# Expert sums of the last two tiles as a dense product with scattered gates, in a one-core encoder step

## Chip, cores and metric

One core of a Trainium2 chip runs one inference step of one layer. The metric is the device time of one execution in microseconds (us). The engines are PE (TensorE, matrix products), DVE (VectorE), ACT (ScalarE), POOL (GpSimd) and SP (SyncE, which only issues transfers here). Sixteen DMA engines move data for all of them.

## The reference, cut to what matters

576 tokens of width 2048 (64 of a sample, 512 of a prompt) go through a projection, chunked attention beside a state-space layer, an output mix with a layer norm (giving x1), and then a channel mixer called PEER, where the change lies:

```python
def _peer(x, wq, keys, u_tab, v_tab):
    q = jnp.einsum('td,de->te', x, wq).reshape(T, PEER_HEADS, 2, PEER_DHALF)
    s = jnp.einsum('thcd,hcnd->thcn', q, keys).astype(jnp.float32)
    v1, i1 = lax.top_k(s[:, :, 0], PEER_TOPK)
    v2, i2 = lax.top_k(s[:, :, 1], PEER_TOPK)
    cand = (v1[..., :, None] + v2[..., None, :]).reshape(T, PEER_HEADS, PEER_TOPK * PEER_TOPK)
    ...
    top_s, pos = lax.top_k(cand, PEER_TOPK)
    idx = jnp.take_along_axis(cidx, pos, axis=-1).reshape(T, PEER_HEADS * PEER_TOPK)
    g = jax.nn.softmax(top_s, axis=-1).reshape(T, PEER_HEADS * PEER_TOPK)
    ...
        a = jnp.einsum('td,tkd->tk', xt, u_tab[it])
        hid = (jax.nn.gelu(a.astype(jnp.float32), approximate=False) * gt).astype(xt.dtype)
        return jnp.einsum('tk,tkd->td', hid, v_tab[it])
```

Each token picks 8 x 16 = 128 of 16384 experts (the same expert may come from several heads). It takes the dot product of x1 with the chosen rows of table U, applies gelu and the gate, and sums the chosen rows of table V with these weights. Both tables have 16384 rows of 2048 floats (134 MB each). A second layer norm gives the output y.

## The kernel before, in words

**Tiles.** The tokens are cut into five tiles: tile 0 (128 prompt tokens), tile 1 (the 64 sample tokens, two choices to a step on 128 partitions), and tiles 2, 3 and 4 (128 prompt tokens each). Tiles 0 and 1 go through everything up to x1 first; the rest of the kernel for the other tokens then runs beside their expert work.

**Rows.** The expert work by gathering is a fixed list `ROWS` (L89) of 896 steps, in this order: U of tile 0 (128), U of tile 1 (64), V of tile 0 (128), V of tile 1 (64), U of tile 2 (128), V of tile 2, 3 and 4 (128 each). One step of this list is called a row below. For each row POOL issues an indirect DMA (`gather`, L592, issued at L612) that brings 128 table rows, one per token, 1 MB in all, into one of up to six slots; DVE (`one_row`, L1360) then multiplies and sums (U rows, L1377) or multiplies by a weight and adds to the sum (V rows, L1393). A gather waits until DVE has used the row that held its slot. DVE's program says by hand how many rows stand between which pieces of its other work (`rows(n)`, `rows_to(i)`).

**Dense U.** For tiles 3 and 4 the U side is not gathered: PE multiplies all 16384 rows of U by the 256 tokens, in 128 blocks of 128 experts (L1897 to L1903). SP loads a block of 1 MB (`experts_in`, L522) into one of four buffers as soon as PE is done with the block four earlier. ACT copies each product out (`products`, L868), SP stores two at a time in DRAM (`products_out`, L527). After the last block POOL fetches the 256 chosen values per token pair from DRAM, one indirect DMA of 128 values of 4 bytes for each step (`e_products`, L616, issued at L621), 32 steps ahead of the V rows of tiles 3 and 4; ACT applies gelu in chunks of 16 (`chunk`) and DVE multiplies by the gates (`weighted_chunk`).

**Order around the change.** DVE: attention with two rows a unit, `rows(55)` beside the mix slabs on PE, the layer norm `ln1` of tiles 2 to 4 with rows between, `rows(53)` beside the query slabs, then the choice of experts for tiles 2, 3 and 4: eight times `rows(5)` and one head (`head`, L1265: twenty sorting steps), then `decode` (L1276) with six more rows, each tile. After that it does rows only, with the `ln2` of each tile between, and ends on `ln2(4, 4)`. PE: mix slabs, transposes, query slabs (32 slabs of 16 matrix products with 384 columns, L1561), scores, dense U, and nothing afterwards. SP: all weight and table loads and the stores to DRAM scratch in one queue. Early in the kernel (64 to 230 us) SP stores tables of the state-space layer to DRAM in a loop over 32 pairs (`ca_store`, `gt_store`), and POOL and ACT wait for these stores to land before they use a buffer again.

Of the kernel before, what the change touches and what calls it, by code (L numbers as in the profile page):

```python
# [14 lines left out]
P = 128  # L15
# [31 lines left out]
NGU = 3  # L47
# [3 lines left out]
EC = 16  # L51
EAHEAD = 32
NE = 2 * KK
# [26 lines left out]
def slab_weight(n):  # L80
    for first, w, count in ((N_UA, W_U, 8), (N_VA, W_V, 8), (N_KA, W_K, 8), (N_QA, W_Q, 8), (N_MA, W_MIX, 16), (N_WA, W_WQ, 16), (N_VB, W_V, 8),
# [9 lines left out]
        + [("u", 2, s) for s in range(KK)] + [("v", 2, s) for s in range(KK)]  # L91
        + [("v", 3, s) for s in range(KK)] + [("v", 4, s) for s in range(KK)])
# [4 lines left out]
R_V3 = R_V2 + KK  # L97
R_V4 = R_V3 + KK
NR = len(ROWS)
SLOT_FROM = [0, 0, TOPK, TOPK, STEPS[0] + 6, R_U2 + 16]  # L100
# [53 lines left out]
def build(nc, a, o):  # L154
    ctx = ExitStack()
    with ctx:
# [111 lines left out]
        idxe = at(FO + 1920, NE).bitcast(U32)  # L268
# [20 lines left out]
        astg = [at(H2 + D + 2 * NSD * j, 2 * NSD).rearrange("p (u n) -> p u n", u=2) for j in range(2)]  # L289
        vstage = at(H4, D)  # L290
        x1f = [at(KO + 6144, D), at(H6, D), at(KO + 4096, D), at(WO, D), at(WO + D, D)]
# [15 lines left out]
        ascr = nc.dram_tensor("expert_scratch", [2 * P * EB * P, 1], F32).ap()  # L307
# [39 lines left out]
        e_got = [sem(f"e_got{j}") for j in range(4)]  # L347
# [8 lines left out]
        scaled, halved = sem("x1_scaled"), sem("even_sum_out")  # L356
# [15 lines left out]
        def _(sp):  # L372
# [44 lines left out]
            for g in range(GP):  # L417
# [104 lines left out]
            def experts_in(j):  # L522
                if j >= 4:
                    sp.wait_ge(ud_used, j - 3)
                sp.dma_start(ud[j % 4].rearrange("p k e -> p (k e)"), a["ut"][j]).then_inc(ud_in[j % 4], 16)

            def products_out(b):  # L527

                sp.wait_ge(a_out, 2 * b + 2)
                sp.dma_start(ascr.rearrange("(u p b n) o -> b p u (n o)", u=2, p=P, n=2 * P)[b], astg[b % 2]  # L530
                             ).then_inc(a_st[b % 2], 16)
# [9 lines left out]

            for j in range(EB):
# [3 lines left out]
                if j == EB - 12:  # L546
                    early_sums()
# [8 lines left out]
            for t in range(NT):  # L556
                t0, n = TILES[t]
                sp.wait_ge(y_ready, t + 1)
                sp.dma_start(o["y"][t0:t0 + n, :], x1f[t][0:n]).then_inc(outs, 16)
# [3 lines left out]
        def _(pool):  # L563
# [28 lines left out]
            def gather(i):  # L592
# [5 lines left out]
                elif s == 0 and kind == "u" or i == R_V3 or i == R_V4:  # L598
                    pool.wait_ge(idx_ready, PH + t)
# [17 lines left out]
            def e_products(e):  # L617
                q = e // EC
                if e % EC == 0 and q >= 4:
                    pool.wait_ge(act_ready, NACT + q - 3)  # L620
                pool.indirect_dma_start(  # L621
                    out=dots[:, 3 * KK + e:3 * KK + e + 1], out_offset=None, in_=ascr,
                    in_offset=bass.IndirectOffsetOnAxis(ap=idxe[:, e:e + 1], axis=0)).then_inc(e_got[q % 4], 16)
# [5 lines left out]
            for i in range(R_V3 - EAHEAD):  # L629
# [5 lines left out]
            pool.wait_ge(idx_ready, PH + NT - 1)  # L635
            for b in range(2):
                pool.wait_ge(a_st[b], 16 * EB // 4)
            for k in range(EAHEAD):
                gather(R_V3 - EAHEAD + k)
                e_products(k)  # L640
            for k in range(NE):
                gather(R_V3 + k)
                if EAHEAD + k < NE:
                    e_products(EAHEAD + k)

        @block.scalar
        def _(act):
# [202 lines left out]
            def gates(t):  # L850
                act.wait_ge(gx, t + 1)
                nc.scalar.activation(rowg[t], rowg[t], ACT.Exp).then_inc(ge, 1)

            def activated(k):
                t, lo, n = PARTS[k]
                act.wait_ge(dots_ready, k + 1)
                if k:
                    act.wait_ge(wts_ready, min(k, NGU))
# [1109 lines left out]
```

## Time and profile before

| | us |
|---|---|
| median of 3 runs | 3706.52 |
| lowest, highest of them | 3704.30, 3709.48 |
| profiled execution: span from the first to the last instruction | 3714.6 |
| what lies around the span in the profiled execution | not shown apart |
| PE busy, share of the span | 2464.5, 66% |
| DVE busy | 2764.5, 74% |
| POOL busy | 1237.7, 33% |
| ACT busy | 332.5, 9% |
| moved by DMA | 1332.4 MB, 359 GB/s on average |
| of it by POOL's queue (the gathers) | 945.2 MB |
| of it by SP's queue | 371.8 MB |

Busy times of an engine add up its instructions; the span is one execution on the slowest core, which is the only one. The span of the profiled execution is 8.1 us above the median of the runs.

### The profile page before, as it was taken

Reading aid. Unit: us, or ns where it says so; the run is one execution under the profiler, and the core shown is the slowest. Engines: PE = TensorE matmul, PEld = TensorE weight load, DVE = VectorE, ACT = ScalarE, POOL = GpSimd, SP = SyncE. Lnnn points to the kernel's source line nnn. Section 1 sums busy time; section 2 is a strip of 40 time slices with the busy share of each in tenths; the row PEclk is TensorE's granted clock in tenths of the full one; section 3 lists DMA queues with packets and bytes.
Section 4 is the critical chain, followed back from the end, with each engine's and each line's share of the span. In section 5 each row is a group of like instructions: output and inputs, shape, how many; then the busy total and the mean of one; then the engine's idle time right before and its main releaser. Section 6 shows DMA issues by size and latency. Waiting matters only on the chain.

```text
span 3714.6 us, 30313 instructions
## 1 busy us (share of the span) xinstructions
PE 2464.5 (66%) x11208; PEld 1898.9 (51%) x11208; DVE 2764.5 (74%) x3210; ACT 332.5 (9%) x832; POOL 1237.7 (33%) x1273
## 2 busy tenths in 40 slices
PE   7798799987965776969989999999978000000000
PEld 7687689544733454545577878777767000000000
DVE  5331220979989997787789889985557999999988
ACT  1212211000002221001010000000000000000000
POOL 2420000122123332222222223222222577777772
PEclk9899899998986667989999999999999555555555
DMA  8774355898999999989999999999999999999998
GB/s 248 223 230 124 136 189 187 272 391 331 353 391 344 410 409 383 422 358 397 422 422 423 423 423 423 423 418 423 423 384 410 409 400 408 409 410 383 393 373 350
DMA packets 296882, 1332.41 MB, mean 359 GB/s; under 512 B 69728, under 2 KB 135808, under 8 KB 145312
## 3 DMA queue, kind: packets, MB, share of 16 engines
q0 software_dynamic: 138624, 945.22, 63.1%
q1 hardware_dynamic: 125376, 371.83, 27.1%
q10 hardware_dynamic: 32736, 13.44, 1.4%
q8 instruction: 89, 1.46, 0.2%
q14 instruction: 57, 0.47, 0.0%
HBM read 1282.60 MB, written 57.20 MB: 361 GB/s over the span
## 4 chain that ended last, share of the span: by engine, by line
PE 34%; DMA 25%; DVE 19%; POOL 9%; issue 9%; ACT 1%; SPq 1%; ACTq 1%; DVEq 0%; POOLq 0%
PE low L1561 18%; DMA arena<-in_ut 16%; PE low L1902 10%; DVE arena L1377 6%; POOL arena L612 5%; POOL arena L621 5%; DVE acc L1393 4%; DMA arena<-in_peer_v,arena 3%; DMA arena<-in_w 2%; DMA arena<-in_peer_u,arena 2%; PE low L1635 1%; PE acc L1635 1%; DMA arena<-y_scratch_b 1%; DVE low L1393 1%; DVE arena L1195 1%
## 5 line engine op out<-in xcount | busy, mean ns | idle before, releaser
L1393 DVE SCALAR_TENSOR_TENSOR acc<-arena,acc 128x2048 f32<-128x2048 f32 x443 | 1042.9, 2354 | 266.1 <-DMA arena<-in_peer_v,arena 229.1
L1561 PE MATMUL low<-arena 128*128 128x192 f32 (+1 forms) x4096 | 1063.2, 419 | 102.1 <-DMA arena<-in_w 76.8
L1902 PE MATMUL low<-arena 128*128 128x256 f32 x4096 | 908.8, 383 | 103.3 <-DMA arena<-in_ut 103.2
L1561 PEld LDWEIGHTS low<-arena 128*128 128x128 f32 x4096 | 736.0, 195 | 378.4 <-DMA arena<-in_w 74.4
L1902 PEld LDWEIGHTS low<-arena 128*128 128x128 f32 x4096 | 781.3, 192 | 230.6 <-DMA arena<-in_ut 109.8
L612 POOL DMA_INDIRECT arena<-in_peer_v,arena x576 | 573.4, 995 | 909.2 <-DVE acc L1393 740.9
L1377 DVE SCALAR_TENSOR_TENSOR arena<-arena,acc 128x2048 f32<-128x2048 f32 x320 | 725.0, 2285 | 118.4 <-DMA arena<-in_peer_u,arena 110.9
L612 POOL DMA_INDIRECT arena<-in_peer_u,arena x320 | 320.0, 1000 | 1197.3 <-DVE arena L1377 862.4
L1393 DVE SCALAR_TENSOR_TENSOR low<-arena,low 128x2048 f32<-128x2048 f32 x126 | 296.6, 2354 | 29.6 <-issue 13.6
L621 POOL DMA_INDIRECT arena<-expert_scratch,arena x256 | 260.7, 1018 | 79.2 <-issue 79.2
L873 ACT COPY arena<-low 128x256 f32<-128x256 f32 x128 | 47.6, 372 | 957.5 <-DMA expert_scratch<-arena 635.3
L1687 PE MATMUL low<-arena 128*128 128x128 f32 x320 | 78.9, 403 | 72.3 <-DVE arena L1204 65.2
L1687 PEld LDWEIGHTS low<-arena 128*128 128x128 f32 x320 | 62.8, 283 | 121.1 <-DVE arena L1204 114.0
L1259 DVE MAX8 arena<-arena 128x8 f32<-128x128 f32 (+1 forms) x120 | 40.5, 338 | 97.8 <-ACT arena L847 94.8
L1195 DVE CUSTOM_DVE_ANT_0 arena<-acc,arena 128x128 f32<-128x128 f32 (+1 forms) x24 | 10.6, 447 | 114.4 <-PE acc L1665 78.5
L670 ACT COPY arena<-low 128x384 f32<-128x384 f32 (+1 forms) x80 | 34.3, 430 | 620.4 <-PE low L1561 598.5
L1109 DVE TENSOR_TENSOR arena<-arena 128x256 f32<-128x256 f32 x32 | 15.5, 484 | 99.1 <-PE acc L1608 98.6
L1240 DVE SCALAR_TENSOR_TENSOR arena<-arena,acc 128x2048 f32<-128x2048 f32 x2 | 4.6, 2289 | 98.3 <-PE acc L1748 98.3
L1671 PE MATMUL low<-arena 64*128 64x256 f32 (+2 forms) x96 | 66.8, 797 | 13.6 <-DVE arena L1195 9.6
L1713 PE MATMUL low<-arena 128*64 128x128 f32 x320 | 73.3, 388 | 0.0
L865 ACT ACTIVATE arena<-arena 128x16 f32<-128x16 f32 x16 | 3.5, 216 | 682.2 <-DMA arena<-expert_scratch,arena 391.6
L581 POOL TENSOR_TENSOR arena<-arena 128x288 f32<-128x288 f32 x32 | 22.6, 705 | 112.2 <-DMA c_scratch<-arena 83.1
(274 smaller groups left out, 1688.0 us busy)
## 6 DMA issues: line engine op xcount, KB each, us to landing
arena<-in_w SPq DMA_DIRECT2D x128, 1024.0 KB
arena<-in_ut SPq DMA_DIRECT2D x128, 1024.0 KB
expert_scratch<-arena SPq DMA_DIRECT2D x64, 256.0 KB
arena<-in_peer_v,arena POOLq DMA_INDIRECT x576
arena<-toeplitz_scratch SPq DMA_DIRECT2D x64, 128.0 KB, 4.1
arena<-c_scratch SPq DMA_DIRECT2D x64, 128.0 KB, 4.7
bias_scratch<-distance_scratch SPq DMA_DIRECT2D x1, 5120.0 KB, 23.2
x_scratch<-arena ACTq DMA_DIRECT2D x5, 1024.0 KB
```

The source lines that it names most:

```text
L612: pool.indirect_dma_start(out=slot[j], out_offset=None, in_=a["peer_" + kind], in_offset=bass.IndirectOffsetOnAxis(ap=idx[:, t * KK + s:t ...
L621: pool.indirect_dma_start(out=dots[:, 3 * KK + e:3 * KK + e + 1], out_offset=None, in_=ascr, in_offset=bass.IndirectOffsetOnAxis(ap=idxe[: ...
L873: nc.scalar.copy(astg[j // 2 % 2].rearrange("p u (i t) -> p i u t", i=2)[:, j % 2], L[j % 4][:, 0:NSD].rearrange("p (u t) -> p u t", u=2)) ...
L1195: nc.vector.tensor_tensor_reduce(S[0:rows, 0:keys], src, bias, -1.0, HIGHEST, ALU.add, ALU.min, accum_out=stat[0:rows, 0:1]).then_inc(mn_r ...
L1377: stt(slot[j], slot[j], 1.0, acc[:, :], ALU.mult, ALU.mult, accum_out=dots[:, t * KK + s:t * KK + s + 1]).then_inc(used, 1)
L1393: stt(held, slot[j], wv_, held, ALU.mult, ALU.add).then_inc(used, 1)
L1561: ins = mm(L[n % 2][:, 0:width], wring[n % 2][:, k, :], rhs(k), start=k == 0, stop=k == KT - 1)
L1635: ins = mm(d, CAy[g % 8][hf(g2), r, :], Hs[hf(g2), r, g, 0:width], start=False, stop=r == 1)
L1671: ins = mm(L[u % 2][:, 0:n], qB[hf(hh), m, P * (j - 1):P * j], kT[hf(hh), m, TS:TS + n], start=True, stop=True)
L1687: ins = mm(L[2][:, P * k:P * k + P], S[:, P * k:P * k + P], dg, start=True, stop=True)
L1713: ins = mm(d, vs, PT[:, P * k:P * k + P], start=k == 0, stop=k == j)
L1902: ins = mm(L[j % 4][:, 0:NSD], ud[j % 4][:, k, :], lane(catB, k)[:, P:NB], start=k == 0, stop=k == KT - 1)
```

## The change

Tiles 3 and 4 get their V sums from a dense product too. `ROWS` loses the V rows of tiles 3 and 4 and has 640 steps. In their place:

- A table of gates in DRAM, one float per expert and token (16.8 MB), is set to zero early in the kernel by 16 stores of 1 MB on SP's queue, one in each of the first 16 rounds of the loop over pairs.
- The choice of experts is made for tile 3, then 4, then 2, with 3, 2 and 2 rows beside each head. The gates of tiles 3 and 4 are summed over equal experts on DVE (`merge`, 128 small operations a tile), then POOL writes them into the table with 256 indirect DMAs of 128 floats (`put_gates`), three after each gather from row 348 on; after every 16 of them POOL waits until they have landed.
- ACT applies gelu to all dense U products as it takes them from PSUM.
- After the dense U stage PE runs a second dense stage: for each of 128 blocks, SP loads 128 rows of V (1 MB) and, in two transfers of 128 KB, the block of gelu values and the block of gates; DVE multiplies these two (`gated_block`), and PE multiplies the result with V into two PSUM tiles of 128 x 2048, in 8 matrix products of 512 columns. DVE gives the first four blocks free at row 450 and spreads the last 190 rows over the blocks. The last four blocks are run by output part, so that `ln2` of tile 3 can begin before PE is done.
- 24 rows fewer stand beside the mix slabs and 24 fewer beside the query slabs; attention keeps two rows a unit.
- U rows of tile 2 multiply by x1 in SBUF instead of a copy in PSUM, and its V rows sum in place there.

The core of the diff:

```diff
-        + [("u", 2, s) for s in range(KK)] + [("v", 2, s) for s in range(KK)]
-        + [("v", 3, s) for s in range(KK)] + [("v", 4, s) for s in range(KK)])
+        + [("u", 2, s) for s in range(KK)] + [("v", 2, s) for s in range(KK)])
...
+CHOSEN = [0, 1, 3, 4, 2]
+R_PUT = [348, 374]
+PUTS = 3
+R_S = 450
...
+                if g == 0:
+                    sp.wait_ge(zero_gates, 1)
+                if g < NZERO // ZPART:
+                    sp.dma_start(gate_scr.rearrange("(p k n) o -> p k (n o)", p=P, n=ZCOL)[:, ZPART * g:ZPART * g + ZPART],
+                                 zG.unsqueeze(1).to_broadcast([P, ZPART, ZCOL])).then_inc(gates_zeroed, 16)
...
+            def block_in(j):
+                if j >= 4:
+                    sp.wait_ge(ud_used, EB + j - 3)
+                sp.dma_start(Wd[j % 4], ascr[j]).then_inc(blk_got[j % 4], 16)
+                sp.dma_start(Gd[j % 4], gate_blk[j]).then_inc(blk_got[j % 4], 16)
...
-            for b in range(EB // 2 - 2, EB // 2):
-                products_out(b)
-            sp.wait_ge(ud_used, EB)
+            for k in range(NT_D):
+                sp.wait_ge(put[k], 16 * KK)
+            for b in range(2):
+                sp.wait_ge(a_st[b], 16 * 2)
+            for j in range(4):
+                block_in(j)
+            for k in range(2):
+                experts_in(EB + 2 * k)
+                products_out(EB // 2 - 2 + k)
+                experts_in(EB + 2 * k + 1)
             for t in (3, 4):
                 sp.dma_start(x1f[t], x1scr[t]).then_inc(late_in, 16)
+            for b in range(2):
+                sp.wait_ge(a_st[b], 16 * EB // 4)
+            for j in range(4, EB):
+                experts_in(EB + j)
+                block_in(j)
+                if j == 8:
+                    early_sums()
...
-            def e_products(e):
+            def put_gates(e):
+                t = e // KK
+                if e % KK == 0:
+                    pool.wait_ge(merged, t + 1)
+                    pool.wait_ge(gates_zeroed, 16 * (NZERO // ZPART))
+                elif e % TOPK == 0:
+                    pool.wait_ge(put[t], 16 * (e % KK))
                 pool.indirect_dma_start(
+                    out=gate_scr, out_offset=bass.IndirectOffsetOnAxis(ap=idxe[:, e:e + 1], axis=0),
+                    in_=rowg[NGU + t][:, e % KK:e % KK + 1], in_offset=None).then_inc(put[t], 16)
...
-                    nc.scalar.copy(astg[j // 2 % 2].rearrange("p u (i t) -> p i u t", i=2)[:, j % 2],
-                                   L[j % 4][:, 0:NSD].rearrange("p (u t) -> p u t", u=2)).then_inc(a_out, 1)
+                    nc.scalar.activation(astg[j // 2 % 2][:, j % 2, :], L[j % 4][:, 0:NSD], ACT.Gelu
+                                         ).then_inc(a_out, 1)
...
+            def merge(t, lo, hi_):
+                w_ = wts[:, t * KK:(t + 1) * KK]
+                for s in range(lo, hi_):
+                    link(stt(same, eid[t], eid[t][:, s:s + 1], w_, ALU.is_equal, ALU.mult,
+                             accum_out=rowg[t][:, s:s + 1]))
...
+            def gated_block(j):
+                dve.wait_ge(blk_got[j % 4], 32 * (j // 4 + 1))
+                tt(Wd[j % 4], Wd[j % 4], Gd[j % 4], ALU.mult).then_inc(w_ready, 1)
...
-            rows(55)
+            rows(31)
             for t in range(NGA, NT):
                 ln1(t, x1s[t], x1s[t], lngB, lnbB, low, rows)
                 rows(2)
-            rows(53)
+            rows(29)
...
             for h in range(PH):
-                rows(5)
+                rows(3)
+                head(3, h)
+            decode(3, rows)
+            for h in range(PH):
+                rows(2)
+                head(4, h)
+                if h == 2:
+                    gate(3)
+                if h >= 3:
+                    merge(3, KK * (h - 3) // 5, KK * (h - 2) // 5)
+            decode(4, rows)
...
+            rows_to(R_S)
+            for j in range(4):
+                gated_block(j)
+            for j in range(4, EB):
+                rows_to(min(NR, R_S + (NR - R_S) * (j - 3) // (EB - 8)))
+                gated_block(j)
...
+            pe.wait_ge(a_out, EB)
+            for j in range(EB):
+                pe.wait_ge(ud_in[j % 4], 16 * ((EB + j) // 4 + 1))
+                pe.wait_ge(w_ready, j + 1)
+                if j < EB - 4:
+                    for t in range(NT_D):
+                        for c in range(4):
+                            ins = y_mm(j, t, c)
+                    ins.then_inc(ud_used, 1)
+            for t in range(NT_D):
+                for c in range(4):
+                    for j in range(EB - 4, EB):
+                        ins = y_mm(j, t, c)
+                    ins.then_inc(y_part, 1)
```

## Rows read from the trace of the kernel before

**Rows 1.** The page's chain that ended last: shares of the span by engine.
```profile
PE 34%; DMA 25%; DVE 19%; POOL 9%; issue 9%; ACT 1%; SPq 1%; ACTq 1%; DVEq 0%; POOLq 0%
```
**Rows 2.** Windows by stage: PE, PEld, DVE, ACT, POOL busy; clock, DMA share, GB/s.
```profile
1448.00:1689.00 241.00, 190.03 (x608) 116.08 (x608) 185.84 (x95) 18.21 (x34) 67.41 (x66) 0.88 0.95 387
1689.00:1868.00 179.00, 177.03 (x608) 107.89 (x608) 135.71 (x60) 14.09 (x27) 53.61 (x58) 1.00 1.01 419
1868.00:2395.00 527.00, 480.98 (x2175) 415.61 (x2175) 467.72 (x812) 27.11 (x70) 133.61 (x132) 0.97 1.02 423
2395.00:2880.00 485.00, 427.72 (x1924) 365.71 (x1922) 321.11 (x256) 27.39 (x68) 122.32 (x119) 0.97 1.01 411
2880.00:3714.60 834.60, 0.20 (x1) 0.00 (x0) 764.25 (x357) 19.92 (x31) 563.85 (x561) 0.50 0.99 393
```
**Rows 3.** Group of the page: dense U on PE, with its idle time.
```profile
L1902 PE MATMUL low<-arena 128*128 128x256 f32 x4096 | 908.8, 383 | 103.3 <-DMA arena<-in_ut 103.2
```
**Rows 4.** Timeline of ACT: copies of two slabs, then of dense U blocks five apart.
```profile
1608.21 0.48 ACT L670 COPY arena<-low 128x384 f32<-128x384 f32 x1 [9.84 <-PE low L1561]
1618.53 0.48 ACT L670 COPY arena<-low 128x384 f32<-128x384 f32 x1 [9.84 <-PE low L1561]
...
1891.45 0.37 ACT L873 COPY arena<-low 128x256 f32<-128x256 f32 x1 [22.73 <-PE low L1902]
...
1925.98 0.37 ACT L873 COPY arena<-low 128x256 f32<-128x256 f32 x1 [6.54 <-PE low L1902]
```
**Rows 5.** Chain in order of time, dense U: start, us, what (x32 is one block).
```profile
2189.40 23.05 DMA arena<-in_ut
...
2212.49 7.19 PE low L1902 x32
```
**Rows 6.** Windows of the V rows alone (L1393) in the last three stages.
```profile
1868.00:2395.00 527.00, 110.03 (x47) 0.97 1.02 423
2395.00:2880.00 485.00, 169.74 (x73) 0.97 1.01 411
2880.00:3714.60 834.60, 720.14 (x307) 0.50 0.99 393
```
**Rows 7.** Windows of the U rows alone (L1377): two instructions a row.
```profile
1868.00:2395.00 527.00, 187.11 (x167) 0.97 1.02 423
2395.00:2880.00 485.00, 102.20 (x90) 0.97 1.01 411
```
**Rows 8.** Timeline of DVE: V rows in a run, and two with a 4-byte gather between.
```profile
2889.39 56.45 DVE L1393 SCALAR_TENSOR_TENSOR acc<-arena,acc 128x2048 f32<-128x2048 f32 x23 [0.21 <-DVE arena L1432]
...
3199.08 2.35 DVE L1393 SCALAR_TENSOR_TENSOR low<-arena,low 128x2048 f32<-128x2048 f32 x1 [0.21 <-issue]
3201.64 2.36 DVE L1393 SCALAR_TENSOR_TENSOR acc<-arena,acc 128x2048 f32<-128x2048 f32 x1 [0.21 <-issue]
```
**Rows 9.** Timeline of DVE: first and last sorting step of one head.
```profile
1872.05 0.29 DVE L1259 MAX8 arena<-arena 128x8 f32<-128x128 f32 x1
...
1878.46 0.42 DVE L1263 FIND_INDEX8 arena<-arena 128x8 uint32<-128x256 f32 x1
```
**Rows 10.** Timeline of POOL: a 4-byte gather and the next row gather.
```profile
2930.67 0.95 POOL L621 DMA_INDIRECT arena<-expert_scratch,arena  x1 [0.30 <-issue]
2931.93 0.94 POOL L612 DMA_INDIRECT arena<-in_peer_v,arena  x1 [0.31 <-issue]
```
**Rows 11.** Timeline: the last row on DVE and the store of the last output.
```profile
3697.50 2.36 DVE L1393 SCALAR_TENSOR_TENSOR low<-arena,low 128x2048 f32<-128x2048 f32 x1
...
3710.31 0.33 SPq L559 DMA_DIRECT2D out_y<-arena  x1
```
**Rows 12.** Windows of the early loop over pairs, columns as in rows 2.
```profile
64.00:110.00 46.00, 33.47 (x256) 26.95 (x254) 13.27 (x27) 8.90 (x31) 14.76 (x21) 0.83 0.96 278
110.00:165.00 55.00, 45.75 (x360) 39.07 (x357) 17.68 (x36) 11.11 (x39) 28.17 (x39) 0.86 0.68 211
```
**Rows 13.** Waits between 60 and 240 us: total, times, longest.
```profile
POOL arena L581 <- DMA c_scratch<-arena: 83.1, 9, 26.3
```

More of the change, by code:

```diff
@@ L267, in build @@
         dots, wts = (at(FO + 640 + 640 * i, 640) for i in range(2))
-        idxe = at(FO + 1920, NE).bitcast(U32)
+        eid = {t: dots[:, t * KK:(t + 1) * KK] for t in range(NGU, NT)}
+        idxe = at(FO + 1920, NT_D * KK).bitcast(U32)
+        same = at(FO + 3556, KK)
         sh2 = at(FO + 2176, 256)
@@ L346, in build @@
         used = sem("row_used")
-        e_got = [sem(f"e_got{j}") for j in range(4)]
+        zero_gates, gates_zeroed, merged = sem("zero_gates"), sem("gates_zeroed"), sem("gates_merged")
+        put = [sem(f"gates_put{k}") for k in range(NT_D)]
+        blk_got = [sem(f"blk_got{j}") for j in range(4)]
+        w_ready, y_part = sem("w_ready"), sem("y_part")
         dots_ready, act_ready, wts_ready = sem("dots_ready"), sem("act_ready"), sem("wts_ready")
@@ L627, in sum_store @@
                 pool.dma_start(vscr[k], vstage).then_inc(v_stored, 16)
-            for i in range(R_V3 - EAHEAD):
+            at_put = 0
+            for i in range(NR):
                 gather(i)
@@ L634, in _ @@
                     sum_store(1)
[L635 to L644, printed above, removed]
+                for _ in range(PUTS):
+                    if at_put < NT_D * KK and i >= R_PUT[at_put // KK]:
+                        put_gates(at_put)
+                        at_put += 1
         @block.scalar
@@ L1383, in one_row @@
                 wv_ = wts[:, t * KK + s:t * KK + s + 1]
-                two = t >= NGU
-                held = low[:, :] if two and s % 2 else acc[:, :]
-                if two and not s:
-                    dve.wait_ge(scaled, t - NGU + 1)
-                    stt(held, slot[j], wv_, x1f[t], ALU.mult, ALU.add).then_inc(used, 1)
-                elif s < (2 if two else 1):
+                held = x1f[2] if t == 2 else acc[:, :]
+                if s == 0 and t < 2:
                     ts_(held, slot[j], wv_, None, ALU.mult).then_inc(used, 1)
                 else:
-                    dve.wait_ge(used, i - 1 if two else i)
+                    dve.wait_ge(used, i)
                     stt(held, slot[j], wv_, held, ALU.mult, ALU.add).then_inc(used, 1)
@@ L1422, in ln2 @@
                 for c in range(4):
[L1423 removed]
+                    part = slice(512 * c, 512 * c + 512)
+                    if t >= NGU:
+                        dve.wait_ge(y_part, 4 * (t - NGU) + c + 1)
+                        link(stt(y[:, part], y[:, part], ALPHA, Yd[t - NGU][:, part], ALU.mult, ALU.add))
+                    ins = nc.vector.bn_stats(bns[0:n, c, :], y[:, part])
                 link(ins)
@@ L1519, in _ @@
+            decode(4, rows)
+            for h in range(PH):
+                rows(2)
                 head(2, h)
+                if h == 2:
+                    gate(4)
+                if h >= 3:
+                    merge(4, KK * (h - 3) // 5, KK * (h - 2) // 5)
             decode(2, rows)
-            rows_to(R_U2 + 4)
-            dve.wait_ge(score_out, 5)
-            for t in (3, 4):
-                for h in range(PH):
-                    rows(5)
-                    head(t, h)
-                decode(t, rows)
@@ L1549, in _ @@
             rows_to(NR)
+            dve.wait_ge(used, NR)
+            ln2(2, 2, nothing)
+            dve.wait_ge(late_in, 32)
+            ln2(3, 3, nothing)
             ln2(4, 4, nothing)
```

191 lines of the change are left out of this document (82 added, 109 removed).

## Prediction

> **What bounds the kernel now.** I read the chain that ended last first. It names no single engine: PE has 34%, DMA 25%, DVE 19% [rows 1], so the share of busy time decides nothing and the kernel has to be read by stages [rows 2]. The reader should see three kinds of stage there. Up to 1868 us PE leads: in the query slabs it is busy 177.0 of 179.0 us. From 1868 to 2880 us, the dense U stage, the DMA engines are full (share 1.01 to 1.02, 411 to 423 GB/s) and PE is nearly so. From 2880 us on PE does nothing, DVE is busy 764.3 of 834.6 us, and DMA is again at 0.99.
>
> Then I asked what a dense block costs. Five blocks in a run are copied out 34.53 us apart, 6.91 us each [rows 4]; that is 16 x 256 = 4096 columns, 1.69 ns a column, and the slabs (10.32 us for 16 x 384 columns [rows 4]) give 1.68. So 128 blocks need at least 884 us at the granted clock of 0.97 to 1.00 [rows 2], the upper of its two levels, 2.4 GHz. The dense U stage takes 1012 us; PE lacks loads for 103.2 us of it [rows 3], and the rest is the start. The chain shows why: a load is issued when the block four earlier is done, lands 23.05 us later, and then come 7.19 us of products [rows 5]. With about three blocks (1.18 MB each with the stored products) in the queue, the loads get some 3.5 MB in 23 us, 154 GB/s; the rest of the 423 goes to the row gathers.
>
> Last, the rows. Between 1868 and 2880 us DVE does 120 V rows [rows 6] and 257 / 2 U rows [rows 7], 249 in all. From 2880 on it does 307 V rows, at 2.45 us in a run and 2.56 with a 4-byte gather between [rows 8].
>
> **The change, part by part.** The sum is made against the profiled span, 3714.6 us; what lies around that span is not shown, and the span is 8.1 us above the median of the runs, so I carry over the difference.
>
> *Removed:* the whole stretch from 2880 on, 834.6 us [rows 2], with 256 rows of 1.05 MB and 256 small gathers. A row's transfer is its 1.05 MB at 423 GB/s, 2.5 us.
>
> *Zero stores.* 16.8 MB at 423 GB/s are 40 us of DMA time, put on SP's queue between the table stores for which POOL already waits 83.1 us [rows 13]. In the first part of that loop the DMA share is 0.96, in the second 0.68, which leaves 18 of 55 us free [rows 12]. So some 20 us do not fit, and stores queue behind them: plus 25 us. Bounds: 0 (POOL's four buffers hide it) and 50 (all of it and some latency).
>
> *Rows beside mix and query slabs.* PE bounds both [rows 2], so 48 rows fewer gain nothing (0 to minus 10). They are not saved either: what stood under PE's work there, 120 us of transfers, must now be moved in the full stages below.
>
> *First dense stage.* DVE now has, from 1868 on: tile 3, 8 x (3 rows of 2.45 + a head of 6.8 to 7.0 [rows 9]) = 115 us and a decode with six wide operations of a row's size and six rows, 30 us; tiles 4 and 2 each 8 x (2 x 2.45 + 7.0) = 95, 30 for the decode, and 128 merges. A merge is not in the trace; by the 0.29 us of a 128 x 128 operation [rows 9] I estimate 0.45 with its accumulated result (0.3 to 0.5), 58 us a tile. That is 145 + 183 + 183 = 511 us, row 360 at 2379 us. Rows are scarce in this time, so PE runs near 6.9 us a block and has some 72 blocks done. Then the puts bind: POOL issues one indirect DMA every 1.25 us [rows 10], so a row with three puts costs 5.0 us; of 256 puts some 54 are out by then, the other 202 take 67 rows, 337 us, and each of their 12 waits for landing holds up the next gather for about one row and its latency, 4 us (estimate from the 2.5 us above), 50 us. That is gather 433 at 2766; the last 20 rows to row 450 at about 3 us: **2826 us**. PE's last 56 blocks at 6.9 to 7.6 us end between 2765 and 2805. So DVE's row 450, not PE, starts the second stage: **2830**. Bounds: 2770 (the waits for landing cost nothing, PE alone decides) and 2880 (nothing gained).
>
> In the Trainium skill, the page "DMA: Bandwidth & Descriptors", section "Specifications", has transfers below 512 B done as read-modify-write. The only 4-byte transfers in the trace are reads, which lengthen a row by 0.11 us [rows 8]; if writes cost twice that, the sum would be 28 us longer at most.
>
> *Second dense stage.* Its block is again 4096 columns: 6.9 us on PE. It loads 1.05 + 0.26 MB, and 190 rows over 120 blocks add 1.58 x 1.05 MB: 2.97 MB, 7.0 us at 423 GB/s. So PE and DMA are both full, with four buffers between them. Low end: 6.9 us. High end: the loop of [rows 5] as it is, 23.05 us grown with the bytes to 25.6, 0.4 us for DVE's product of 256 columns (as the 0.42 of [rows 9]), one row in front of it on DVE on average (1.5 to 2.5) and 6.9 on PE, over four blocks: 8.6 us. I take 7.3: rows here are limited by DVE's order (1.58 a block against 1.9 in the first stage), which is nearer to the low end. With four first blocks at 6.9: 28 + 124 x 7.3 = **933 us** (883 to 1094). Queued behind DVE's wait for a block are the next rows, and behind these POOL's next gathers; PE waits for DVE.
>
> *Transfers and norms inside it.* The x1 and sum loads and two stores (7 MB, 17 us), and `ln2` of tiles 0 and 1, which holds DVE for some 12 us each while its products are due: plus 25 (0 to 45).
>
> *Tail.* After PE's last block one tile's sum, norm and store remain; the 17.1 us after the last row now [rows 11], less the row itself: 15.
>
> Sum: 2830 + 933 + 25 + 15 = 3803, and 25 for the zeros, 3828: 113 more than 3714.6. From the median: **3820 us**, 3% slower. The change takes 268 MB of gathers away and puts 184 MB back, but it adds 883 us of PE work in series behind the first 884, where PE was idle before.
>
> **Rivals.**
> *Both dense stages run at PE's pace.* The loads get what they need whenever rows are waiting for DVE, and row 450 comes before the last U block: 2770 + 883 + 15 = 3668, 12 for the zeros, 3680, or 3672 from the median, 1% faster. For it: total traffic falls, and a block's 7.0 us of DMA is only just above 6.9. It decides as soon as a set of loads lands within three blocks, 20.7 us, of its issue. Against it: a smaller set takes 23.05 us now [rows 5]. The page named above, in its section "Queues, rings and completion order", has each DMA engine take its queues in turn, packet by packet. By that the loads would have half of 423 GB/s and a set 6.2 us, and this rival would hold; the 154 GB/s behind [rows 5] speak against equal turns. Chance 0.17.
> *Loads starve.* The loop stays as slow as in [rows 5]: 8.6 us a block, 161 us more, 3980. For it: two more loads in each set, and DVE's order behind them. Against it: fewer rows compete. Chance 0.12.
> *No net change:* a mixture of the first and the forecast, within 0.2%. Chance 0.05. That the change fails to remove the rows can be left out: the list of rows has 640 entries.
>
> **How the numbers follow.** The forecast, slower by 1 to 6%, has 0.66. About 0.2% is what a measurement of this kernel can tell from no change. Faster: 0.17; within: 0.05; slower: 0.66 + 0.12 = 0.78. The range goes from 3690 (most of the first rival lies below, and the mixtures above) to 3920 (a block at 8.1 us): outside are some 0.10 below and 0.10 above.
>
> **What would show it.** In the changed profile: the first block of the second stage near 2850 us (with the zeros), well after the last U block, with PE waiting for DVE; POOL's puts in steps of 1.25 us with gaps after every 16; the DMA share at 1.0 in the second stage, and PE waiting there for V loads or for DVE, 7 to 7.6 us a block; the loop over pairs some 25 us longer. A second stage at 6.9 us a block that starts before 2800, or a start of the kernel without delay, would prove the sum wrong.

## The result and the profile after

The changed kernel takes 3887.18 us against 3705.41 for the kernel before (medians of four runs each): ratio 1.0492, 95% interval 1.0476 to 1.0509. One of its four runs was slow, 4252.78 us at a mean granted clock of 0.774 instead of 0.91, and the ratio leaves it out. The profiled span is 3885.4 us, 170.8 more than the 3714.6 before; the forecast was 113 more. The side was right, and the time lies inside the range; the miss, 57 us on the span, is 77 us at the seam between the two dense stages, less 20 behind it.

The chain that ended last, by engine, as in [rows 1]: DMA has lost its share, DVE has gained.

```profile
PE 39%; DVE 27%; DMA 17%; POOL 9%; issue 5%; SPq 1%; ACT 1%; ACTq 0%; DVEq 0%; POOLq 0%
```

The page's groups for both dense stages, the puts and DVE's product of a block (count, busy us and mean ns, idle before and its releaser). L1937 answers to [rows 3]: 7.5 us of waits for loads instead of 103.2.

```profile
L1937 PE MATMUL low<-arena 128*128 128x256 f32 x4096 | 886.4, 380 | 7.5 <-DMA arena<-in_ut 7.5
...
L1943 PE MATMUL acc<-arena 128*128 128x512 f32 x1024 | 473.4, 606 | 189.5 <-DVE arena L1382 189.5
...
L672 POOL DMA_INDIRECT gate_scratch<-arena x256 | 295.0, 1153 | 132.9 <-issue 73.8
...
L1382 DVE TENSOR_TENSOR arena<-arena 128x256 f32<-128x256 f32 x128 | 53.9, 423 | 401.8 <-DMA arena<-gate_scratch 401.4
```

Windows of the changed kernel, columns as in [rows 2]: two of the early loop (they answer to [rows 12]), then the choice of experts, the V rows of tile 1, the U rows of tile 2 with puts, the last rows before the second stage, the second stage, the tail.

```profile
64.00:110.00 46.00, 31.33 (x231) 25.62 (x229) 10.01 (x24) 6.90 (x23) 8.61 (x12) 0.79 1.02 321
110.00:165.00 55.00, 36.84 (x256) 30.03 (x256) 14.03 (x26) 9.30 (x34) 20.83 (x29) 0.69 1.03 373
1903.00:2410.00 507.00, 507.00 (x2341) 445.98 (x2341) 466.45 (x1255) 36.66 (x82) 136.12 (x125) 1.00 0.88 332
2410.00:2522.00 112.00, 112.00 (x521) 98.59 (x520) 43.47 (x22) 6.14 (x16) 72.95 (x76) 1.00 0.94 345
2522.00:2872.00 350.00, 267.10 (x1238) 234.80 (x1236) 119.34 (x101) 14.98 (x39) 261.60 (x200) 0.89 0.77 273
2872.00:2931.60 59.60, 0.00 (x1) 0.03 (x1) 39.58 (x36) 0.26 (x1) 38.13 (x23) 0.50 1.01 408
2931.60:3874.00 942.40, 895.44 (x2048) 392.00 (x2048) 526.47 (x427) 2.71 (x6) 354.87 (x185) 0.98 0.98 394
3874.00:3885.40 11.40, 0.04 (x1) 0.00 (x0) 6.51 (x6) 0.29 (x1) 0.00 (x0) 0.61 0.22 92
```

PE's timeline at the seam and near the end of the second stage: start, us, idle before and its releaser.

```profile
1902.74 886.36 PE L1937 MATMUL low<-arena 128*128 128x256 f32 x4096 [7.49 <-DMA arena<-in_ut]
2931.60 6.74 PE L1943 MATMUL acc<-arena 128*128 128x512 f32 x8 [142.50 <-DVE arena L1382]
...
3843.58 16.72 PE L1943 MATMUL acc<-arena 128*128 128x512 f32 x32 [6.10 <-DVE arena L1382]
```

The reader is to see four things. In the early loop DMA is now full where it had room, and PE gets less done. The first dense stage runs without a gap, 1902.74 to 2789.1 us. Then PE stands still for 142.5 us, its granted clock at 0.50, the lower level; DMA is not full while the puts go (0.77). The second stage, once begun, has DMA at 0.98: 911.98 us from its first block to its last four, over 124 blocks, is 7.35 us each.

What PE waits for is the first product on DVE, which stands behind row 450 and behind SP's wait for the last put, issued at 2871.9 us. So POOL was read next. The first two lines are the puts (L672), the other two the row gathers (L660), each in the windows of V rows and of U rows.

```profile
2410.00:2522.00 112.00, 55.34 (x57) 1.00 0.94 345
2522.00:2872.00 350.00, 187.21 (x149) 0.89 0.77 273
...
2410.00:2522.00 112.00, 17.60 (x19) 1.00 0.94 345
2522.00:2872.00 350.00, 73.79 (x50) 0.89 0.77 273
```

A put goes from 0.97 to 1.26 us, a gather from 0.93 to 1.48, on average. The timelines show that it is not an even slowing. POOL first, then DVE over the same time:

```profile
2614.48 2.79 POOL L660 DMA_INDIRECT arena<-in_peer_u,arena  x1 [0.31 <-issue]
2617.58 0.98 POOL L672 DMA_INDIRECT gate_scratch<-arena  x1 [0.30 <-issue]
...
2625.27 2.27 POOL L672 DMA_INDIRECT gate_scratch<-arena  x1 [0.30 <-issue]
2627.85 2.98 POOL L660 DMA_INDIRECT arena<-in_peer_u,arena  x1 [0.31 <-issue]
```

```profile
2614.13 2.29 DVE L1405 SCALAR_TENSOR_TENSOR arena<-arena 128x2048 f32<-128x2048 f32 x1 [3.71 <-DMA arena<-in_peer_u,arena]
...
2624.41 2.29 DVE L1405 SCALAR_TENSOR_TENSOR arena<-arena 128x2048 f32<-128x2048 f32 x1 [7.98 <-DMA arena<-in_peer_u,arena]
...
2627.69 2.29 DVE L1405 SCALAR_TENSOR_TENSOR arena<-arena 128x2048 f32<-128x2048 f32 x1 [0.98 <-DMA arena<-in_peer_u,arena]
```

The POOL operations that begin inside one of these DVE rows end 0.84 to 0.85 us after the row does (2617.27 after 2616.42, 2627.54 after 2626.70, 2630.83 after 2629.98); the one that begins between rows takes 0.98. These rows read both operands from SBUF (`arena<-arena`); the V rows before 2522 us have one operand in PSUM. The theory taken into the experiments: puts on POOL set row 450 and with it the second stage, and the U rows of tile 2 hold those puts up.

### The profile page after: what moved, and what is told of

It reads as the page before. It is cut to its first block, busy times and chain, and to the rows that moved or that the text cites. A ratio compares the mean times of both kernels' runs of the same rounds, so it can differ in the third digit from the quotient of the medians.

```text
span 3885.4 us, 34751 instructions
## 1 busy us (share of the span) xinstructions
PE 3357.8 (86%) x13256; PEld 2304.1 (59%) x13256; DVE 2298.7 (59%) x3582; ACT 321.5 (8%) x810; POOL 1236.1 (32%) x1017
## 4 chain that ended last, share of the span: by engine, by line
PE 39%; DVE 27%; DMA 17%; POOL 9%; issue 5%; SPq 1%; ACT 1%; ACTq 0%; DVEq 0%; POOLq 0%
PE low L1596 18%; PE acc L1943 8%; PE low L1943 8%; DMA arena<-gate_scratch 7%; DVE arena L1405 6%; POOL gate_scratch L672 6%; DVE acc L1417 6%; POOL arena L660 3%; DVE arena L1374 2%; DMA arena<-in_peer_u,arena 2%; DMA arena<-in_w 2%; DMA gate_scratch<-arena 2%; DVE arena L1284 1%; DVE arena L1281 1%; DVE arena L1282 1%
## 5 line engine op out<-in xcount | busy, mean ns | idle before, releaser
L1596 PEld LDWEIGHTS low<-arena 128*128 128x128 f32 x4096 | 740.2, 196 | 371.2 <-DMA arena<-in_w 71.7
L1937 PE MATMUL low<-arena 128*128 128x256 f32 x4096 | 886.4, 380 | 7.5 <-DMA arena<-in_ut 7.5
L1937 PEld LDWEIGHTS low<-arena 128*128 128x128 f32 x4096 | 779.7, 190 | 114.0 <-issue 7.7
L660 POOL DMA_INDIRECT arena<-in_peer_v,arena x320 | 452.1, 1413 | 1104.4 <-DVE acc L1417 710.0
L660 POOL DMA_INDIRECT arena<-in_peer_u,arena x320 | 405.5, 1267 | 1046.3 <-DVE arena L1405 701.1
L1943 PE MATMUL acc<-arena 128*128 128x512 f32 x1024 | 473.4, 606 | 189.5 <-DVE arena L1382 189.5
L1417 DVE SCALAR_TENSOR_TENSOR acc<-arena,acc 128x2048 f32<-128x2048 f32 x190 | 447.2, 2354 | 229.3 <-DMA arena<-in_peer_v,arena 127.7
L1943 PEld LDWEIGHTS acc<-arena 128*128 128x128 f32 x1024 | 197.4, 195 | 447.3 <-issue 447.3
L1405 DVE SCALAR_TENSOR_TENSOR arena<-arena,acc 128x2048 f32<-128x2048 f32 x192 | 436.3, 2284 | 44.5 <-DMA arena<-in_peer_u,arena 40.4
L1943 PE MATMUL low<-arena 128*128 128x512 f32 x1024 | 459.8, 592 | 0.0
L1405 DVE SCALAR_TENSOR_TENSOR arena<-arena 128x2048 f32<-128x2048 f32 x128 | 291.3, 2289 | 248.6 <-DMA arena<-in_peer_u,arena 248.3
L1943 PEld LDWEIGHTS low<-arena 128*128 128x128 f32 x1024 | 194.6, 190 | 245.2 <-issue 245.2
L672 POOL DMA_INDIRECT gate_scratch<-arena x256 | 295.0, 1153 | 132.9 <-issue 73.8
L1417 DVE SCALAR_TENSOR_TENSOR arena<-arena 128x2048 f32<-128x2048 f32 x128 | 300.4, 2347 | 5.4 <-DVE arena L1367 0.4
L1722 PEld LDWEIGHTS low<-arena 128*128 128x128 f32 x320 | 65.1, 292 | 119.1 <-DVE arena L1225 113.4
L1374 DVE SCALAR_TENSOR_TENSOR arena<-arena 128x128 f32<-128x128 f32 x256 | 90.1, 352 | 10.2
```

Source lines behind the costliest of these rows:

```text
L660: pool.indirect_dma_start(out=slot[j], out_offset=None, in_=a["peer_" + kind], in_offset=bass.IndirectOffsetOnAxis(ap=idx[:, t * KK + s:t ...
L672: pool.indirect_dma_start(out=gate_scr, out_offset=bass.IndirectOffsetOnAxis(ap=idxe[:, e:e + 1], axis=0), in_=rowg[NGU + t][:, e % KK:e % ...
L1374: link(stt(same, eid[t], eid[t][:, s:s + 1], w_, ALU.is_equal, ALU.mult, accum_out=rowg[t][:, s:s + 1]))
L1405: stt(slot[j], slot[j], 1.0, x1f[2] if t == 2 else acc[:, :], ALU.mult, ALU.mult, accum_out=dots[:, t * KK + s:t * KK + s + 1]).then_inc(u ...
L1417: stt(held, slot[j], wv_, held, ALU.mult, ALU.add).then_inc(used, 1)
L1596: ins = mm(L[n % 2][:, 0:width], wring[n % 2][:, k, :], rhs(k), start=k == 0, stop=k == KT - 1)
```

## Experiments

Times of different chips differ by up to 0.8% (the kernel before took 3705.1 beside e1 to e4, 3729.7 beside e5 to e8, 3701.6 beside e9 to e11), so stages are compared by their marks in the trace. Each of e1 to e11 was timed once. The start of dense U moves by itself: with the zero stores where the change put them it is at 1902.74 in the changed kernel, 1896.95, 1891.39, 1901.86 and 1898.96 in e1 to e4, 1897.58 and 1898.80 in e6 and e7. What follows moves along: the first put is issued at 2247.9, 2242.1 and 2236.5 us in the changed kernel, e1 and e2. So the size of the gap on PE says more about the seam than the start of the second stage does.

**e1, U rows of tile 2 read PSUM.**

```
 if kind == "u" and s == 0 and t == 2:
     dve.wait_ge(x1p_in, 16)
+    place(2, x1f[2])
...
-    stt(slot[j], slot[j], 1.0, x1f[2] if t == 2 else acc[:, :], ALU.mult, ALU.mult,
+    stt(slot[j], slot[j], 1.0, x1f[2] if i >= R_S else acc[:, :], ALU.mult, ALU.mult,
...
 rows_to(R_S)
+dve.wait_ge(used, R_S)
```

> Ahead of row 384 DVE copies tile 2's inputs into PSUM, and the U rows of tile 2 up to row 449 read that copy, so no row before the second stage has both operands in SBUF; the rows behind it stay as they are. Theory (puts on POOL set row 450, and within them the all-SBUF rows of DVE hold POOL's indirect DMAs): the gathers and puts issued between 2522 and 2877 us all take 0.9 to 1.3 us, a row there 5.1 us instead of 6.5, the last put is issued near 2805 instead of 2872, the first matmul of the second stage stands at 2855 to 2875 instead of 2931.6, the time falls by 55 to 75 us to 3812 to 3832. Rival 1 (the landing waits set it) and rival 2 (the rows' transfers set it): the second stage starts within 10 us of 2931, the time within 10 us of 3887.

Measured: 3831.44 us, 56 less. POOL's puts and gathers from 2522 us to the last put, and PE's first block of the second stage:

```profile
2522.00:2812.00 290.00, 140.21 (x144) 0.96 0.88 322
...
2522.00:2812.00 290.00, 47.33 (x49) 0.96 0.88 322
```

```profile
2872.23 6.32 PE L1945 MATMUL acc<-arena 128*128 128x512 f32 x8 [88.81 <-DVE arena L1382]
```

Puts and gathers are back at 0.97 us each, and the second stage starts 59.4 us sooner, with the same puts, gathers and transfers. That settles the cause of the longer operations: where DVE's second operand lies. Of the 59.4 us, 5.8 were there before dense U began; the gap on PE shrank by 53.7, from 142.5 to 88.8. That is 16 short of the 70 us of excess in the windows above, as the waits for landing grew from 59.2 to 75.0 us.

**e2, landing waits out of the way.** Half of the gates, those of odd heads, go to a scratch that is not read.

```
-elif e % TOPK == 0:
-    pool.wait_ge(put[t], 16 * (e % KK))
+elif e % TOPK == 0 and h >= 2:
+    pool.wait_ge(put[h % 2], 16 * TOPK * (h // 2) + 8 * KK * t)
 pool.indirect_dma_start(
-    out=gate_scr, ...
+    out=(gate_scr, gate_scr2)[h % 2], ...
```

> The gates of the odd heads go to a second scratch that nothing reads (so half of the gates are left out of the product), and each group of 16 puts waits for the landing of the group before the last one instead of the last. The count of puts is the same. Theory: the 59 us of landing waits on POOL go and nothing else does; the all-SBUF rows still hold the puts, so the second stage starts at 2870 to 2890, 40 to 60 us sooner, total 3825 to 3845. Rival 1 (landings are the whole of what is missing): it starts at 2790 to 2810, total 3745 to 3765. Rival 2 (transfers): no change within 10 us.

Measured: 3837.91 us. POOL's group of puts, and PE at the seam:

```profile
L674 POOL DMA_INDIRECT gate_scratch<-arena x128 | 151.4, 1183 | 39.0 <-issue 39.0
```

```profile
2880.21 6.16 PE L1945 MATMUL acc<-arena 128*128 128x512 f32 x8 [102.58 <-DVE arena L1384]
```

No wait for landing is left, a put still takes 1.18 us, and the second stage starts 51.4 us sooner. But 11.4 of these were there before dense U began; the gap on PE shrank by 39.9 us, to 102.6. So the 59.2 us of waits were worth some 40, the low end of the theory, and are not the whole of what was missing.

**e3, no puts at all** (the gates stay zero).

> Leaves out all 256 puts (the gates stay zero); merges, rows and second stage stay. Theory: row 450 is then waiting on DVE well before the first dense stage ends near 2790, the second stage starts at 2790 to 2805, the time is 3745 to 3765. Rival 2 (the rows' gathers and transfers themselves set row 450): it starts past 2850, time above 3805.

Measured: 3764.13 us. PE waits in the last part of the first stage and the second, its first block there, and a window before it:

```profile
PE acc L1942 <- DVE arena L1381: 42.0, 16, 10.4
PE low L1936 <- DMA arena<-in_ut: 4.4, 4, 1.1
```

```profile
2816.16 3.67 PE L1942 MATMUL acc<-arena 128*128 128x512 f32 x8 [0.52 <-issue]
```

```profile
2522.00:2780.00 258.00, 240.01 (x1087) 206.18 (x1086) 129.40 (x114) 13.07 (x34) 57.53 (x58) 0.99 0.99 411
```

The gap is gone: the second stage follows the first at once, and the 42 us of waits for DVE are sixteen short ones inside it. The first now ends at 2816 instead of 2789: rows that come sooner fill the DMA engines (0.99, where it was 0.77 to 0.94), and dense U waits 28.5 us for its loads. My start of 2790 to 2805 missed that. Without puts and gap 3764 is still 59 us above the kernel before. The zero stores, and the 48 rows more in two stages near full, are still in it; how much is due to each was not separated here.

**e4, no row transfers in the second stage** (rows from 450 on are computed on old data).

```
 def gather(i):
+    if i >= R_S:
+        return
```

> Leaves out the gathers from row 450 on; DVE still computes those rows, on what lies in the slots. Theory for the second stage (the DMA engines are full, 404 to 415 GB/s, 190 row transfers among them): without those transfers a block takes PE's own 6.86 to 6.95 us instead of 7.35, the time falls by 50 to 60 us to 3827 to 3837. Rival (each block waits for the latency of its loads and of DVE's product): 7.3 us a block stays, time within 10 us of 3887.

Measured: 3831.97 us. The second stage, and its two ends on PE:

```profile
2927.00:3800.00 873.00, 866.02 (x2005) 383.51 (x2006) 519.59 (x416) 2.42 (x5) 0.00 (x0) 0.99 0.56 196
```

```profile
2927.84 6.51 PE L1948 MATMUL acc<-arena 128*128 128x512 f32 x8 [142.72 <-DVE arena L1384]
...
3788.52 16.55 PE L1948 MATMUL acc<-arena 128*128 128x512 f32 x32 [6.14 <-DVE arena L1384]
```

860.68 us over 124 blocks is 6.94 us each instead of 7.35, with the DMA engines at 0.56. DVE's products and its rows are still there, so the latency rival falls: it was the row transfers. The edit also takes away DVE's waits for row data, but in the changed kernel these come to only 2.7 us in this stage.

**e5, zero stores later**, half a MB behind each slab's load at 462 to 660 us.

> The zero stores go from the early loop (60 to 165 us, DMA share above 1.0) to the slabs between 462 and 660 us (share 0.5 in the changed kernel), half a MB behind each slab's load; nothing else changes. Theory: the early loop takes what it took before the change, the last query slab and the first dense U block come 18 to 27 us sooner, the time falls to 3860 to 3869. Rival: the stores only move the stall to the slabs' loads, each some 1.3 us later, and the time stays within 8 us of 3887.

Measured: 3909.15 us. In e6, which ran on the same chip, the zero stores are where the change put them. PE's first dense block in e5, then in e6, and PE's waits for slabs between 455 and 670 us in the two:

```profile
1920.60 886.27 PE L1941 MATMUL low<-arena 128*128 128x256 f32 x4096 [7.45 <-DMA arena<-in_ut]
```

```profile
1897.58 886.42 PE L1937 MATMUL low<-arena 128*128 128x256 f32 x4096 [7.42 <-DMA arena<-in_ut]
```

```profile
PE low L1600 <- DMA arena<-in_w: 28.1, 18, 3.4
```

```profile
PE low L1596 <- DMA arena<-in_w: 8.1, 2, 7.3
```

The rival was right, and by more than it said: dense U comes 23 us later, not sooner. A DMA share of 0.57 there (462 to 660 us in e6) did not mean room; each store stood before the next slab's load in SP's queue, and 18 slabs came late. These are 20 of the 23 us; the rest lies outside this window and is not explained.

**e6, eight puts a row for tile 3**, four for tile 4.

> Eight puts a row for tile 3 and four for tile 4 instead of three; same rows, same puts. Theory (POOL's puts behind 2410 us set row 450, while POOL idles for DVE's rows during the heads of tile 2): the 128 puts of tile 3 are issued by 2420 instead of 54 of them, some 74 fewer stand behind, at 1.15 us and a landing wait for every 16, so the second stage starts 80 to 105 us sooner at 2827 to 2852, time 3782 to 3807. Rival: the puts hold up the gathers of the rows beside the heads, the choice of tile 2 ends 30 us or more later, and the second stage starts past 2880.

Measured: 3832.3 us; the gap on PE is 94.6 instead of 142.5 us.

```profile
2878.57 5.14 PE L1943 MATMUL acc<-arena 128*128 128x512 f32 x8 [94.56 <-DVE arena L1382]
```

The gap is 48 us smaller, half of what I expected. Some 105 puts, not 128, were out by 2410 us, and five gathers fewer (68 instead of 73). The last put began at 2726.8 us, but row 450 came only at 2878: POOL then waited for slots, DVE for the rows to land, and the DMA engines were full.

```profile
2780.00:2840.00 60.00, 4.01 (x19) 3.19 (x17) 38.64 (x35) 0.38 (x1) 17.56 (x17) 0.58 1.02 420
```

**e7, the 48 rows back beside the slabs** (`rows(55)` and `rows(53)` again, 2, 1 and 1 rows a head).

> The 48 rows are taken back beside the mix and query slabs, and 24 fewer stand beside the heads (2, 1, 1 a head instead of 3, 2, 2), so that decoding tile 2 ends at row 384; the puts start at rows 364 and 378, ten and four a row. Theory: the rows beside the slabs cost no slab time (dense U starts within 8 us of 1903), the choice of experts ends 40 to 60 us sooner, row 450 and all puts are done before the first dense stage ends, the second stage starts at 2785 to 2805 and takes 7.3 to 7.4 us a block as now; time 3735 to 3765. Rival (the second dense stage and the rows are bound by DMA over the whole stretch from 1903 us on): dense U itself gets slower, ends past 2810, and the time is above 3765.

Measured: 3821.41 us. PE's waits from 1880 to 2900 us, DVE's from 1900 to 2800, POOL's to 2932:

```profile
PE low L1937 <- ACT arena L913: 45.2, 2, 39.2
PE acc L1943 <- DMA arena<-in_peer_v: 24.2, 1, 24.2
```

```profile
DVE acc L1417 <- DMA arena<-in_peer_v,arena: 117.2, 14, 16.8
```

```profile
POOL gate_scratch L672 <- DVEq L1377: 133.4, 2, 94.3
```

The rows cost the slabs nothing that shows above the scatter (dense U at 1898.80, 1.2 us after that of e6), as both theories had it. But POOL, standing 133.4 us at the first put of a tile, had the next rows' gathers behind it, then ten puts between two gathers; DVE waited for rows, the choice for tile 2 came late, and with it the exponential for which ACT held up the products of dense U. Neither theory had that wait.

**e8, zero stores of e5, rows and puts of e7, PSUM operand of e1, 470 rows.**

> Zero stores beside the slabs at 462 to 660 us, the U rows of tile 2 before the second stage read their inputs from PSUM, 48 rows back beside the slabs, puts ten and four a row, and 470 rows (not 450) before the second stage. Theory: dense U starts at 1880 and ends at 2765 to 2785, the second stage starts there, and with 170 rows left takes 6.9 to 7.1 us a block, 875 to 900 us, and 12 behind it; time 3655 to 3700, below the kernel before. Rival (DMA is full from 1880 us on): the first dense stage loses what the second gains, 7.2 us or more a block in one of them, time 3700 to 3740.

Measured: 3836.11 us, above both forecasts. It inherits both faults: dense U starts at 1930.75, PE waits 44.6 us for ACT in it and 46.0 at the seam.

**e9, zero stores in one go near 416 us.**

```
 weights(N_MA, 2)
+sp.wait_ge(zero_gates, 1)
+for g in range(NZERO // ZPART):
+    sp.dma_start(gate_scr...[:, ZPART * g:ZPART * g + ZPART], zG...).then_inc(gates_zeroed, 16)
 sp.wait_ge(cat_ready, 2)
```

> The changed kernel with its sixteen zero stores (1 MB each) issued in one go behind the first two mix slabs' loads, near 416 us, where the DMA share is 0.3 and SP then waits 43.6 us for DVE; their source is another stretch of SBUF, zeroed after the states. Theory (the stores cost only where the DMA engines or a slab's load are in their way): the early loop and the slabs go back to their times before the change, the first dense U block starts at 1878 to 1886, 16 to 25 us sooner, and all behind it with it, time 3860 to 3871 on a chip that gives 3705 for the kernel before. Rival (16 MB of stores cost some 20 us of slab time anywhere): U starts past 1895.

Measured: 3872.7 us. The early loop, and the first dense block:

```profile
110.00:165.00 55.00, 45.65 (x346) 38.11 (x347) 16.98 (x36) 10.61 (x38) 24.50 (x34) 0.81 0.63 201
```

```profile
1887.87 886.28 PE L1939 MATMUL low<-arena 128*128 128x256 f32 x4096 [7.41 <-DMA arena<-in_ut]
```

The loop's second part is as in [rows 12], and dense U starts 14.9 us sooner, a little short of the forecast; in e10 and e11, with the same stores, it starts at 1884.34 and 1886.80. The three lie between 1884 and 1888, the seven with the stores in the early loop between 1891 and 1903, the kernel before at 1882.43. By the means, 1886.3 and 1898.3, the place of the stores cost some 12 of 16 us.

**e10 and e11, rows and puts spread by hand.** Zero stores of e9, PSUM operand of e1, rows of e7; ACT's `gates` moved to products 17, 43 and 73; 466 or 484 rows before the second stage.

```
-PUTS = 3
+PUTS = {369: 16, **{i: 3 for i in range(370, 375)}, **{i: 14 for i in range(375, 382)}, 382: 16, 383: 8,
+        **{i: 3 for i in range(384, 390)}, **{i: 2 for i in range(390, NR)}}
...
-for _ in range(PUTS):
+for _ in range(PUTS.get(i, 0)):
```

> Zero stores in the gap; the 48 rows back beside the slabs, 24 fewer beside the heads; puts spread by hand, so that POOL has fetched the rows that decode needs before it starts on a tile's puts, 14 a row beside the heads of tile 2, two a row behind; ACT's gate exponentials moved to where DVE has the logits; PSUM inputs for the early U rows of tile 2; 466 rows before the second stage. Theory (puts and rows before 2785 us were what was late): the first dense stage starts near 1882 and ends at 2765 to 2790 with under 15 us of waits, the second stage starts within 15 us of that end and takes 6.9 to 7.1 us a block; time 3655 to 3700. Rival (DMA is full over both dense stages): the second stage starts at once but one of the stages takes 7.2 us a block or more; time 3705 to 3740.

> As e10 but with 484 rows before the second stage. Theory: 18 more row transfers, 1.05 MB each, go from the second stage to the first; if the second stage of e10 is above 6.9 us a block and the first has DMA time to spare, the time is 5 to 25 us below e10. Rival: they make dense U wait for its loads or the second stage wait for row 484, and the time is 5 to 40 us above e10.

Measured: e10 3687.2, e11 3728.41 us. Windows of both dense stages of e10, and its waits on PE:

```profile
1884.34:2773.87 889.53, 886.68 (x4097) 779.32 (x4097) 595.51 (x1392) 57.76 (x138) 394.10 (x389) 1.00 0.88 334
2773.87:3674.00 900.13, 885.91 (x2048) 390.69 (x2048) 488.00 (x390) 2.76 (x7) 317.73 (x167) 0.99 0.97 389
```

```profile
PE acc L1948 <- DVE arena L1384: 14.2, 5, 6.2
...
PE low L1942 <- DMA arena<-in_ut: 9.8, 3, 7.5
```

And the same wait in e11:

```profile
PE acc L1948 <- DVE arena L1384: 54.1, 4, 38.7
```

In e10 PE works through both stages with 24 us of waits, and its marks and its time fall inside the theory's bounds. In e11 the second stage waits 38.7 us for row 484, as its rival had it. From 2600 us to the seam the DMA engines are full in e11, and at 1.02 in e10 as well, so 18 rows more had no room:

```profile
2600.00:2790.00 190.00, 173.45 (x802) 151.70 (x800) 111.68 (x97) 10.11 (x27) 67.09 (x71) 0.97 1.01 415
```

With one timing of each, 41 us apart, the best number of rows before the seam is below 484; more than that the two don't say.

**e12, e10 timed.**

> The kernel of e10 unchanged, timed in five rounds beside the kernel before, since the one pair of times of e10 (3687.2 against 3701.6, 0.4%) is twice what separates a gain from no change. Theory (PE works through both dense stages with some 25 us of waits, where the kernel before has over 100 us of waits in its one): ratio 0.994 to 0.998, its interval below 1. Rival (the one pair was luck): ratio 0.998 to 1.003.

Measured: 3689.85 (seven runs) against 3702.95 us (eleven), ratio 0.9967, interval 0.9954 to 0.9980: 0.3% faster than the kernel before, 5% faster than the change as made.

## Why the prediction was right or wrong

**Zero stores:** +25 (0 to 50) forecast. Dense U starts 20.3 us later in the profiled run, 1902.74 against 1882.43, and 9 to 19 later in the six others with the same stores. The waits of [rows 13] went from 83.1 to 113.4 us, and in e9 they are at 89.2. Right in mechanism, and a little large in size; e9 shows that the place makes most of the cost.

**48 rows beside the slabs:** no gain was forecast, and none came: put back in e7, they cost the slabs 1.2 us. That these rows are then moved in the full stages was said but bore no price of its own. e3, without puts and gap, is still 59 us above the kernel before, with DMA at 0.99 ahead of the seam, and e10, with the rows back among its edits, is below it; what the rows alone are worth was not separated, since e7 brought a wait of its own.

**First dense stage on PE:** forecast to end at 2765 to 2805 and later by the zeros; it ended at 2789.1, at 6.92 us a block. That rows must be scarce for this is borne out by e3, where they came sooner and the stage ended at 2816.

**The step that failed, by its size:** row 450 at 2826 and the second stage at 2830, with the zeros 2855; it began at 2931.6, 77 us later. The mechanism (puts on POOL make rows scarce, DVE's row 450 and not PE starts the stage) held: without puts the gap vanishes (e3). The mis-sized term is POOL's step of 1.25 us for a put or gather, taken from [rows 10], where DVE's rows have an operand in PSUM. That step holds up to 2522 us (0.97 and 0.30). Behind it 149 puts and 50 gathers took 42.5 and 27.5 us more than at the earlier means, 70 us together, where 77 were missing; e1 took this excess away, and the gap on PE shrank by 53.7, less than 70 as the waits for landing grew. Those waits, estimated at 50, came to 59.2, and without them (e2) the gap was 39.9 us smaller. The last term held: behind the last put DVE did 17 rows in 55 us, 3.2 us each, where 3 were forecast.

**Second dense stage:** 7.3 us a block forecast, 7.35 measured; with the transfers and norms 958 forecast, 942.4 measured. The 7.35 contains these transfers and norms, so the extra 25 was mostly counted twice. That PE and DMA are both near full there is shown by e4: 6.94 without the row transfers.

**Tail:** 15 forecast, 11.4 measured.

**Sum:** the forecast's 3828, plus 77 at the seam, less 16 in the second stage and 4 in the tail, is the 3885 of the span. That the time still fell inside the range is in part luck: the seam passed its own upper bound, 2880 and 25 for the zeros, by 27 us, and the range had its room above for a slower block, which did not come.

**The rivals.** "Both stages at PE's pace" did not come in the change, since row 450 was late. It was no mistake about what the stages can do: e10 comes close to it, with a span of 3685.4 against its 3680, though with the zero stores, the puts and the rows placed anew. Its condition, a set of loads landing within 20.7 us of its issue, was met on the whole in the second stage of the changed kernel, where the blocks of gates landed after 16.3 us in the median (4.6 to 31.6). For the same reason "loads starve" at 8.6 us a block did not come. The prediction's argument from [rows 5] against equal turns does not hold. The queues of the kernel before from 1900 to 2800 us, POOL's and then SP's (packets, MB, share of the engines' time):

```profile
q0 software_dynamic: 32195, 234.47, 62.6%
q1 hardware_dynamic: 32998, 141.45, 38.7%
```

The two moved nearly as many packets, but SP's are smaller, 4.3 KB in the mean against 7.3. Turns packet by packet would look like this, with SP at 157 GB/s, near the 154 read from [rows 5]; no run shows more than that they fit. Half of the bytes, which the prediction took from equal turns, does not follow from them. So the case against the first rival rested in part on a wrong reading; what decided against it, the late row 450, has nothing to do with that argument.

## What to carry to other kernels

Price the queue that issues a transfer as a resource beside the transfer itself: 256 puts of 512 bytes move almost nothing, but on the engine that also fetches the rows they took at least 0.97 us each and the waits behind them. A wait in such a queue belongs where enough rows have been fetched to last over it. Work that is taken from under another stage's cover has to be paid in the stage to which it goes; here the change paid, by 0.3%, only in e10, where it was put back, the zero stores and an operand were moved, and the puts were spread until both dense stages ran with hardly a gap.

## What the runs showed of the hardware

Not expected: a DVE instruction with both 128x2048 operands in SBUF holds an indirect DMA that POOL begins meanwhile until some 0.85 us after its own end (2.27 to 2.98 us instead of 0.97), and moving one operand to PSUM removes that (e1: 193 operations at a mean of 0.97). The Trainium skill's page "SBUF — State Buffer", section "Who interferes with whom", has a DVE instruction with two SBUF inputs contend with a GpSimd instruction that reads SBUF; the trace agrees, with the numbers above, and a put or gather here reads its indices from SBUF. Read ahead of the forecast, it would have made POOL's step in the U rows of tile 2 longer than that of [rows 10].

Also not expected: a stretch in which the DMA engines are at 0.57 had no room for half a MB behind each load (e5), while one at 0.30, in which SP waited for DVE, took 16.8 MB at little cost: dense U then started 2 to 5 us later than in the kernel before (e9 to e11).
